# A hybrid trunk's Fourier layer: norm written by column halves, four modulation units placed behind a branch, the first w_fnet unit split earlier, sums placed ahead of the rests

## The chip, the cores and the metric

One core of one Trainium2 chip runs the program. The metric is device time in microseconds (us) of one execution, as the median of several runs. Engines are named as in the profile: PE is TensorE (PEld its weight loads), DVE is VectorE, ACT is ScalarE, POOL is GpSimd, SP issues the large loads.

## What is computed

The reference is one step of a two-layer trunk over 384 tokens of width 1024: 128 prompt tokens and 256 latent tokens. Each layer is a mixer followed by a hierarchical mixture of 16 experts. The mixer of layer 0 is convolution and attention; the mixer of layer 1, which matters here, is Fourier mixing:

```python
def fourier_mix(h, w):
    z = h.astype(jnp.float32).reshape(B, L, N_FOURIER_GROUPS, D // N_FOURIER_GROUPS)
    f = jnp.fft.fftn(z, axes=(1, 3), norm='ortho').real.astype(h.dtype).reshape(B, L, D)
    return f @ w
```

There are 4 groups of 256 channels, and the transform runs over the tokens of a pass and the channels of a group. Its input is h = rms_norm(y) * gain * (1 + scale) + shift, where shift, scale and the output gate come from a modulation product, SiLU(c) @ w_mod, of which each layer needs six rows of 1024.

## The kernel before

Every engine has a program of its own, written out by hand; they meet in semaphores, and the order on an engine is the order in the code. SP issues the large loads in one queue into a ring of six raw slots of 1 MB: 48 units of w_mod (L433, "plain" units 0 to 47), the units of w_in, w_out and w_fnet, and the expert weights. A load waits until the slot's last user has released it (L386).

**End of layer 0.** The gathered expert rows are summed into y on DVE (L1951 to L1958). TensorE adds the last two experts in `late_all` (L1107) and then runs modulation units 40 to 47 in `last_plain` (L1118), all inside an If on the largest expert count (L1124). Its Else (L1127 to L1160) holds a long program for overflowing experts, which these inputs don't take. Units 46 and 47 go into the slots of units 40 and 41 (L476), the four w_fnet units into those of 42 to 45 (L478), and the first two expert loads of layer 1 into those of 46 and 47. When the sums of squares are there, POOL makes the reciprocal root (L531) and DVE runs `norm(2)` (L1663): for each of three token tiles a product and an addition over 1024 columns. ACT copies the last modulation row out of PSUM (L1249) and stores it; POOL makes the next modulation set of it in `finish(3)` (L551), whose last product (L570) TensorE transposes at the start of the projection (L770).

**The Fourier transform.** For each group q of 256 channels TensorE runs `stage1(q)` (L975, the transform over tokens, 6 products) and `stage2(q)` (L987, over channels, 6 products), in the order 0, 1, then stage 2 of q behind stage 1 of q + 1. Between them ACT and DVE each copy half of stage 1's result into P (`p_out`, L1405 and L1847). After stage 2, ACT copies the odd part (`odd_out`, L1212), DVE makes sum and difference of even and odd part (`sum_difference`, L1852) into one of two buffers, ACT rounds them to the high part in six copies (`f_hi`, L1219), and DVE makes the low part by six subtractions, the rests of the group (`f_lo`, L1858).

**The projection.** `project(WF, 1)` (L765) multiplies high and low parts with w_fnet's four units, each split into a high part by ACT (`split`, L1187) and a low part by DVE (`rest`, L1619). It waits for all low parts (L1009), starts with the transpose of the modulation set, and needs the first unit's rest; the other units' splits and rests follow behind the groups. ACT's order of the layer is L1409 to L1423 and DVE's L1865 to L1880:

```python
p_out(0); p_out(1); odd_out(0); p_out(2); f_hi(0); odd_out(1); p_out(3); f_hi(1); split(WF)   # ACT
odd_out(2); f_hi(2); odd_out(3); f_hi(3)
p_out(0); p_out(1); sum_difference(0); p_out(2); f_lo(0); sum_difference(1); p_out(3); f_lo(1)   # DVE
rest(WF); sum_difference(2); f_lo(2); sum_difference(3); f_lo(3); rest(WF + 1); rest(WF + 2)
```

The experts of layer 1 follow behind the projection and the routing; experts 2 to 13 stand in a loop of six passes (L1084).

Of the kernel before, what the change touches and what calls it, by code (L numbers as in the profile page):

```python
# [19 lines left out]
TB = 3  # L20
# [16 lines left out]
WIN, WOUT, WF, END = 0, 10, 14, 18  # L37
# [125 lines left out]
def build(nc, x_prompt, x_sample, cache_k, cache_v, c, c_ctx, w_mod, b_mod, norm1_g, norm2_g, w_in_even,  # L163
# [8 lines left out]
    with ctx:  # L172
# [149 lines left out]
        s_cbp, s_shl, s_cb = sem("shift_logits_then_spread"), sem("shift_logits_copied"), sem("logit_offsets")  # L322
        s_yc, s_yt, s_yT, s_sqc = sem("y_chunk"), sem("y_transposed"), sem("y_T"), sem("sq_chunk")
        s_hj = sem("h_gained")
        s_lgT, s_lgc = sem("logits_T"), sem("logits_T_copied")
        s_mx = sem("largest_count")
        s_rg, s_re, s_sel, s_cum, s_route = sem("gate_in"), sem("gate_exp"), sem("selected"), sem("counted"), sem("routed")
# [391 lines left out]
        def _(pe):  # L719
# [128 lines left out]
            for l in range(2):  # L848
# [119 lines left out]
                    project(WOUT, 0)  # L968
                else:

                    pe.wait_ge(s_h, 9)
                    pe.wait_ge(s_pev, 9)
                    pe.wait_ge(s_iota, 32)

                    def stage1(q):  # L975
                        if q >= 2:
                            pe.wait_ge(s_Pa, 4 * (q - 1))
                            pe.wait_ge(s_Pd, 4 * (q - 1))
                        for jj in range(2):
                            dc = slice(256 * q + 128 * jj, 256 * q + 128 * jj + 128)  # L980
                            b = 2 * (q % 2) + jj
                            mm(ps[:, b, 0:128], h[:, 0, dc], dftt[:, 0:128], True, True)
                            mm(ps[:, b, 128:384], h[:, 1, dc], dftt[:, 128:384], True, False)
                            last = mm(ps[:, b, 128:384], h[:, 2, dc], dftt[:, 384:640], False, True)
                        last.then_inc(s_s1, 1)
# [129 lines left out]
                    late(2, 1).then_inc(s_oc, 1)  # L1115

                O = OV[l]
                def last_plain():  # L1118
                    if l == 0:
                        pe.wait_ge(s_gu, 2)  # L1120
                        for q in range(40, 48):
                            plain(q, 4 + q // 44)

                with pe.If(cnt < CAP + 1):  # L1124
                    late_all()
                    last_plain()
                with pe.Else():  # L1127
                    for b in (1, 2, 3):
                        with pe.Fori(0, NE) as e:
                            n0 = NE * (b - 1)  # L1130
                            pe.wait_ge(O["g"], e * 16 + 16 * (n0 + 1))
                            v = xg[0:CAP, :].rearrange("p (c k) -> p k c", k=8)
                            for k in range(8):
                                last = nc.tensor.transpose(ps[:, k // 4, 128 * (k % 4):128 * (k % 4) + CAP], v[:, k, :], cst[0:CAP, 0:CAP])
                            last.then_inc(O["tp"], 1)
                            pe.wait_ge(O["xt"], e + (n0 + 1))
                            for u in range(6):
                                if u == 4:
                                    pe.wait_ge(O["hid"], e + (n0 + 1))
                                    v = hid[0:CAP, :].rearrange("p (c k) -> p k c", k=4)  # L1140
                                    for k in range(4):
                                        last = nc.tensor.transpose(ps[:, 4, 128 * k:128 * k + CAP], v[:, k, :], cst[0:CAP, 0:CAP])
                                    last.then_inc(O["htp"], 1)
                                    pe.wait_ge(O["ht"], e + (n0 + 1))
                                pe.wait_ge(O["w"][u % 2], e * 48 + 16 * (3 * n0 + u // 2 + 1))
                                if u < 4:
                                    w = wov[:, u % 2, :].rearrange("p (k n) -> p k n", k=4)
                                    for k in range(4):
                                        kk = 4 * (u % 2) + k
                                        last = mm(ps[0:CAP, 2 + u // 2, :], xTo[:, kk, 0:CAP], w[:, k, :], kk == 0, kk == 7)  # L1150
                                else:
                                    w = wov[:, u % 2, :].rearrange("p (k n) -> p k n", k=2)
                                    for k in range(2):
                                        kk = 2 * (u - 4) + k
                                        for o in range(2):
                                            last = mm(ps[0:CAP, 5 + o, :], hTo[:, kk, 0:CAP], w[:, k, 512 * o:512 * o + 512], kk == 0, kk == 3)
                                last.then_inc(O["u"], 1)
                    pe.wait_ge(O["y"], 6 * NE)
                    late_all()
                    last_plain()  # L1160

        def overflow_act(act, l):
            O = OV[l]
# [22 lines left out]
        def _(act):  # L1186
# [71 lines left out]
            for l in range(2):  # L1258
# [140 lines left out]
                else:  # L1399
                    router_in(1)  # L1400
                    squares(0)
                    rows(7, 4)
                    rows(8, 5)
                    def p_out(q):
                        act.wait_ge(s_s1, q + 1)  # L1405
                        for dst, src in p_parts(q, 0):
                            nc.scalar.activation(dst, src, ACT.Copy).then_inc(s_Pa, 1)

                    p_out(0)  # L1409
                    p_out(1)  # L1410
                    odd_out(0)
                    p_out(2)
                    f_hi(0)
                    odd_out(1)
                    p_out(3)
                    f_hi(1)
                    split(WF)
                    odd_out(2)
                    f_hi(2)
                    odd_out(3)  # L1420
# [189 lines left out]
        def _(dve):  # L1610
# [52 lines left out]
            def norm(j):  # L1663

                dve.wait_ge(s_rstd, j + 1)
                dve.wait_ge(s_par, 32 * j)
                for t in range(TB):
                    cond = min(t, 1)
                    link(nc.vector.scalar_tensor_tensor(out=h[:, t, :], in0=y[:, t, :], scalar=small[:, 3 + t:4 + t],
                                                        in1=par[:, 1, cond, :], op0=ALU.mult, op1=ALU.mult))  # L1670
                    nc.vector.tensor_tensor(h[:, t, :], h[:, t, :], par[:, 0, cond, :], ALU.add).then_inc(s_h, 1)

            def project(g0):

# [45 lines left out]
            for l in range(2):  # L1720
# [122 lines left out]
                else:  # L1843
# [6 lines left out]
                            nc.vector.tensor_copy(dst, src).then_inc(s_Pd, 1)  # L1850

                    def sum_difference(q):  # L1852
                        dve.wait_ge(s_oz, 2 * q + 2)
                        even = ps[:, 4 + 2 * (q % 2), 0:HALF]
                        nc.vector.tensor_tensor(sd[:, q % 2, 0, :], even, oz[:, q % 2, :], ALU.add).then_inc(s_sd, 1)
                        nc.vector.tensor_tensor(sd[:, q % 2, 1, :], even, oz[:, q % 2, :], ALU.subtract).then_inc(s_sd, 1)

                    def f_lo(q):  # L1858
                        for i, ((dst, src), (hi, _)) in enumerate(zip(f_parts(q, hTl), f_parts(q, hTh))):
                            dve.wait_ge(s_fh, 6 * q + (i + 1 if i < 2 else 6))  # L1860
                            if i == 4:
                                dve.wait_ge(s_fl, 6 * q + 4)
# [1 line left out]

                    p_out(0)  # L1865
                    p_out(1)
                    sum_difference(0)
                    p_out(2)
                    f_lo(0)
                    sum_difference(1)  # L1870
                    p_out(3)
                    f_lo(1)
                    rest(WF)
                    sum_difference(2)
                    f_lo(2)
                    sum_difference(3)
                    f_lo(3)
                    rest(WF + 1)
                    rest(WF + 2)
# [153 lines left out]
```

## Time and profile before

| what | us |
|---|---|
| median of three runs (963.15 to 964.05) | 963.57 |
| the profiled execution | 957.66 |
| its span, first to last instruction | 955.8 |
| PE busy | 834.9 |
| DVE busy | 400.5 |
| ACT busy | 204.6 |
| POOL busy | 317.9 |

Busy times are shares of the profiled execution's span. The mean granted clock of TensorE over the span is 0.949 of full speed. Idle time of an engine is put down to what released the engine last; "issue" is time in which it waited for nothing that the profile shows.

### The profile page before, as it was taken

How to read it: one execution, taken by the hardware profiler on the slowest of the kernel's cores; microseconds unless marked ns; L12 is line 12 of the kernel's file. 1: busy time of each engine (PE TensorE's matmuls, PEld its weight loads, DVE VectorE, ACT ScalarE, POOL GpSimd, SP SyncE). 2: the span in 40 equal slices, each digit the busy share in tenths (PEclk: the TensorE clock that was granted, in tenths of full speed). 3: DMA queues.
4: the chain of work that ended last, by engine and by line, in shares of the span. 5: the costliest groups of instructions: out<-in, count | busy, mean ns of one | idle time of the engine just before them, and what ended most of it. 6: DMA issues, size and time to landing. Idle time of an engine off the chain costs nothing.

```text
span 955.8 us, 27528 instructions
## 1 busy us (share of the span) xinstructions
PE 834.9 (87%) x12258; PEld 624.1 (65%) x12258; DVE 400.5 (42%) x671; ACT 204.6 (21%) x430; POOL 317.9 (33%) x345
## 2 busy tenths in 40 slices
PE   3699997768959999999999857895999999999991
PEld 1598883438836677777777635892567777777770
DVE  1559599856373412121112365527432212121326
ACT  2454227643220001000000124412010001010021
POOL 3327654240023342434352312001424342524231
PEclk8899999889979999999999979897999999999996
DMA  9993888788289999999999996307899999999951
GB/s 359 304 381 113 302 301 346 274 279 332 108 332 356 412 414 414 417 417 412 416 410 412 403 365 245 106 28 310 339 397 415 409 417 415 415 413 415 411 188 68
DMA packets 79099, 317.12 MB, mean 332 GB/s; under 512 B 15971, under 2 KB 30711, under 8 KB 53936
## 3 DMA queue, kind: packets, MB, share of 16 engines
q1 hardware_dynamic: 56256, 272.12, 71.9%
q0 software_dynamic: 17120, 40.19, 11.5%
q10 hardware_dynamic: 5648, 3.75, 1.3%
q8 instruction: 55, 0.90, 0.4%
q14 instruction: 20, 0.16, 0.0%
HBM read 304.76 MB, written 22.71 MB: 343 GB/s over the span
## 4 chain that ended last, share of the span: by engine, by line
PE 66%; DVE 13%; DMA 10%; ACT 5%; issue 3%; ACTq 1%; POOL 0%; SPq 0%; DVEq 0%; POOLq 0%
PE ps L721 65%; DMA raw<-in_w_in_even 4%; DMA raw<-in_w_mod 4%; DVE conv L1758 4%; DMA wrow<-wcd 2%; DVE L L1622 2%; ACT H L1195 1%; ACT pA L1354 1%; ACT prod L1310 1%; PE ps L779 1%; DVE share L1923 1%; ACTq L1252 1%; ACT hTh L1227 1%; ACT pB L1354 0%; ACT cat L1377 0%
## 5 line engine op out<-in xcount | busy, mean ns | idle before, releaser
L721 PE MATMUL ps<-wring,xT 128*32 128x256 f32 x6144 | 338.2, 379 | 5.8 <-DVE xT L1898 3.3
L721 PEld LDWEIGHTS ps<-wring,xT 128*32 128x32 f32 x6144 | 237.6, 110 | 100.6 <-DVE xT L1898 4.2
L721 PE MATMUL ps<-wring,hT 128*32 128x256 f32 x3072 | 172.5, 379 | 1.9 <-issue 1.9
L675 POOL DMA_INDIRECT ysl<-yrow,stab x84 | 83.8, 998 | 250.4 <-ACT yrow L1443 223.7
L721 PEld LDWEIGHTS ps<-wring,hT 128*32 128x32 f32 x3072 | 120.7, 110 | 47.4 <-issue 2.8
L1905 DVE TENSOR_TENSOR hid<-ps,sg 128x384 f32<-128x384 f32 x32 | 17.8, 556 | 283.3 <-ACT sg L1437 283.3
L721 PE MATMUL ps<-H,hTh 128*128 128x256 f32 x336 | 98.3, 293 | 1.4 <-DVE zpad L1770 1.4
L667 POOL DMA_INDIRECT xg<-xs,stab x84 | 85.7, 1021 | 37.9 <-issue 32.8
L721 PE MATMUL ps<-H,hTl 128*128 128x256 f32 x336 | 95.8, 285 | 0.0
L721 PE MATMUL ps<-L,hTh 128*128 128x256 f32 x336 | 95.8, 285 | 0.0
L1437 ACT ACTIVATE sg<-ps 128x384 f32<-128x384 f32 x32 | 15.7, 491 | 338.9 <-PE ps L721 338.9
L721 PE MATMUL ps<-raw,cS 128*32 128x256 f32 x768 | 55.9, 430 | 28.3 <-DMA raw<-in_w_mod 26.2
L1758 DVE SCALAR_TENSOR_TENSOR conv<-zpad,cw,conv 128x399 f32<-128x399 f32 x90 | 73.3, 866 | 0.4
L721 PEld LDWEIGHTS ps<-H,hTh 128*128 128x128 f32 x336 | 65.2, 194 | 4.3 <-issue 2.1
L1898 DVE STREAM_TRANSPOSE xT<-xg 128x768 f32<-128x768 f32 x28 | 44.6, 1593 | 53.3 <-DMA xg<-xs,stab 53.3
L721 PEld LDWEIGHTS ps<-H,hTl 128*128 128x128 f32 x336 | 65.3, 194 | 0.0
L721 PEld LDWEIGHTS ps<-L,hTh 128*128 128x128 f32 x336 | 65.2, 194 | 0.0
L602 POOL TENSOR_TENSOR conv<-conv,prod 128x399 f32<-128x399 f32 x30 | 39.0, 1302 | 65.1 <-ACT prod L1310 55.1
L1443 ACT ACTIVATE yrow<-ps 128x768 f32<-128x768 f32 x32 | 26.0, 811 | 151.7 <-PE ps L721 151.7
L721 PEld LDWEIGHTS ps<-raw,cS 128*32 128x32 f32 x768 | 23.4, 119 | 51.9 <-DMA raw<-in_w_mod 20.9
L1622 DVE TENSOR_TENSOR L<-raw,H 128x2048 fp32r<-128x2048 f32 x18 | 42.4, 2365 | 24.3 <-ACT H L1195 24.2
L530 POOL TENSOR_SCALAR small<-small 128x3 f32<-128x3 f32 (+2 forms) x9 | 1.7, 188 | 143.5 <-DVE small L1882 104.8
(280 smaller groups left out, 839.6 us busy)
## 6 DMA issues: line engine op xcount, KB each, us to landing
wring<-in_w_gate_exp SPq DMA_DIRECT2D x64, 1024.0 KB, 11.8
wring<-in_w_up_exp SPq DMA_DIRECT2D x64, 1024.0 KB, 13.8
wring<-in_w_down_exp SPq DMA_DIRECT2D x64, 1024.0 KB, 16.3
raw<-in_w_mod SPq DMA_DIRECT2D x48, 1024.0 KB, 9.1
raw<-in_w_in_even SPq DMA_DIRECT2D x10, 1024.0 KB, 20.2
par<-modd POOLq DMA_DIRECT2D x10, 1024.0 KB, 9.6
raw<-in_w_out_even SPq DMA_DIRECT2D x4, 1024.0 KB, 13.9
raw<-in_w_fnet SPq DMA_DIRECT2D x4, 1024.0 KB, 17.0
```

The costliest lines, as they stand in the source:

```text
L602: nc.gpsimd.tensor_tensor(conv[:, 0, :], conv[:, 0, :], prod[:, tap % 2, :], ALU.add).then_inc(s_ptap, 1)
L667: pool.indirect_dma_start(out=xg3[e % 2][:, s, :], out_offset=None, in_=xs4, in_offset=bass.IndirectOffsetOnAxis(ap=stab[:, 16 * s + e:16 ...
L675: pool.indirect_dma_start(out=ysl4, out_offset=bass.IndirectOffsetOnAxis(ap=stab[:, 16 * s + e:16 * s + e + 1], axis=0), in_=yrow3[:, s, : ...
L721: return nc.tensor.matmul(out, a, b, start=start, stop=stop)
L779: last = nc.tensor.transpose(ps[:, bank, 128 * t:128 * t + 128], y[:, t, 128 * k:128 * k + 128], ident)
L1195: nc.scalar.activation(H[:, g % SPL, :], raw[:, ring(g) % RAW, :], ACT.Copy).then_inc(s_hi, 1)
L1437: nc.scalar.activation(sg3, hid_ps[:, :, 0, :], ACT.Silu).then_inc(s_sg, 1)
L1443: nc.scalar.activation(yrow15[:] if e + 1 == NE else yrow3, ps[:, 5:8, 0:256], ACT.Copy).then_inc(s_yev, 1)
L1622: nc.vector.tensor_tensor(L[:, g % SPL, :], raw[:, ring(g) % RAW, :], H[:, g % SPL, :].bitcast(f32), ALU.subtract).then_inc(s_lo, 1)
L1758: ins = nc.vector.scalar_tensor_tensor(out=conv[:, cc, :], in0=src, scalar=cw[:, cc, tap:tap + 1], in1=conv[:, cc, :], op0=ALU.mult, op1=A ...
L1898: nc.vector.transpose(xT[:, e % 2, :, :].rearrange("p s (k n) -> p s k n", k=8), xg3[e % 2].rearrange("p s (n k) -> p s k n", k=8)).then_i ...
L1905: nc.vector.tensor_tensor(hid3, hid_ps[:, :, 1, :], sg3, ALU.mult).then_inc(s_hid, 1)
```

## The change

Units 40 to 43 stay inside the If (and inside the Else), and units 44 to 47 follow behind both. The norm runs over columns 0 to 511 of all three tiles and then over 512 to 1023; a new semaphore counts the halves, stage 1 of group 0 waits for the first and stage 1 of group 2 for the second, and a one-column memset raises the old semaphore by three at the end. On ACT the split of the first w_fnet unit moves from behind `f_hi(1)` to behind `p_out(1)`; on DVE its rest moves to ahead of `sum_difference(0)`. DVE's sums of groups 2 and 3 move ahead of most of the rests of the group before, and they wait for the rests of the group two back.

```diff
-                    pe.wait_ge(s_h, 9)
+                    pe.wait_ge(s_hn, 1)
...
                     def stage1(q):
+                        if q == 2:
+                            pe.wait_ge(s_hn, 2)
...
-                def last_plain():
+                def last_plain(q0):
                     if l == 0:
                         pe.wait_ge(s_gu, 2)
-                        for q in range(40, 48):
+                        for q in range(q0, q0 + 4):
                             plain(q, 4 + q // 44)
                 with pe.If(cnt < CAP + 1):
                     late_all()
-                    last_plain()
+                    last_plain(40)
...
                     late_all()
-                    last_plain()
+                    last_plain(40)
+                last_plain(44)
...
                     p_out(0)
                     p_out(1)
+                    split(WF)
                     odd_out(0)
...
                     f_hi(1)
-                    split(WF)
                     odd_out(2)
...
-                for t in range(TB):
-                    cond = min(t, 1)
-                    link(nc.vector.scalar_tensor_tensor(out=h[:, t, :], in0=y[:, t, :], scalar=small[:, 3 + t:4 + t],
-                                                        in1=par[:, 1, cond, :], op0=ALU.mult, op1=ALU.mult))
-                    nc.vector.tensor_tensor(h[:, t, :], h[:, t, :], par[:, 0, cond, :], ALU.add).then_inc(s_h, 1)
+                for c in (slice(0, 512), slice(512, 1024)):
+                    for t in range(TB):
+                        cond = min(t, 1)
+                        link(nc.vector.scalar_tensor_tensor(out=h[:, t, c], in0=y[:, t, c], scalar=small[:, 3 + t:4 + t],
+                                                            in1=par[:, 1, cond, c], op0=ALU.mult, op1=ALU.mult))
+                        ins = nc.vector.tensor_tensor(h[:, t, c], h[:, t, c], par[:, 0, cond, c], ALU.add)
+                        if t == 2:
+                            ins.then_inc(s_hn, 1)
+                        else:
+                            link(ins)
+                dve.wait_ge(s_hn, 2)
+                nc.vector.memset(rt[:, 718:719], 0.0).then_inc(s_h, 3)
...
                     def sum_difference(q):
+                        if q >= 2:
+                            dve.wait_ge(s_fl, 6 * (q - 1))
                         dve.wait_ge(s_oz, 2 * q + 2)
...
-                    def f_lo(q):
+                    def f_lo(q, i0=0, i1=6):
                         for i, ((dst, src), (hi, _)) in enumerate(zip(f_parts(q, hTl), f_parts(q, hTh))):
+                            if not i0 <= i < i1:
+                                continue
...
                     p_out(0)
                     p_out(1)
+                    rest(WF)
                     sum_difference(0)
                     p_out(2)
                     f_lo(0)
                     sum_difference(1)
                     p_out(3)
-                    f_lo(1)
-                    rest(WF)
+                    f_lo(1, 0, 2)
                     sum_difference(2)
-                    f_lo(2)
+                    f_lo(1, 2, 6)
+                    f_lo(2, 0, 2)
                     sum_difference(3)
+                    f_lo(2, 2, 6)
                     f_lo(3)
```

## Rows read from the trace of the kernel before

**Rows 1.** Stretches: us, busy by engine PE, PEld, DVE, ACT, POOL, clock, DMA.

```profile
553.00:601.30 48.30, 28.71 (x224) 19.70 (x224) 27.96 (x62) 17.99 (x60) 8.26 (x15) 0.80 0.73 276
601.30:653.50 52.20, 48.92 (x365) 43.98 (x365) 23.56 (x37) 13.64 (x37) 3.28 (x5) 0.93 0.32 116
```

**Rows 2.** Chain that ended last, in order of time: start, us, what.

```profile
560.75 1.30 DVE h L1669
...
568.22 2.50 issue
...
601.30 0.34 PE ps L770
```

**Rows 3.** PE's timeline: start, us, instruction, count, idle time before and releaser.

```profile
553.08 5.39 PE L721 MATMUL ps<-raw,cS 128*32 128x256 f32 x96 [2.10 <-DVE y L1958]
561.00 1.50 PE L721 MATMUL ps<-raw,cS 128*32 128x256 f32 x16 [2.53 <-DMA raw<-in_w_mod]
564.32 1.93 PE L721 MATMUL ps<-raw,cS 128*32 128x256 f32 x16 [1.82 <-DMA raw<-in_w_mod]
570.72 6.55 PE L721 MATMUL ps<-dftt,h 128*128 128x128 f32 x23 [4.47 <-issue]
...
579.46 2.44 PE L721 MATMUL ps<-dftt,h 128*128 128x128 f32 x12
581.74 2.21 PE L721 MATMUL ps<-P,dftt 128*128 128x194 f32 x12
```

**Rows 4.** DMA queues, stretch 568 to 569: queue, kind, packets, MB, share of 16 engines.

```profile
q8 instruction: 1, 0.02, 6.7%
```

**Rows 5.** Stretches as in rows 1, for TensorE's granted clock (third figure from the right).

```profile
561.00:562.50 1.50, 1.50 (x16) 0.45 (x16) 1.47 (x2) 0.00 (x0) 0.00 (x0) 0.67 0.97 380
...
574.70:576.70 2.00, 2.00 (x12) 1.78 (x11) 0.75 (x4) 0.68 (x4) 0.83 (x2) 0.89 0.99 407
...
590.60:601.30 10.70, 0.01 (x1) 0.00 (x0) 7.28 (x17) 6.26 (x20) 0.00 (x0) 0.74 0.45 163
```

**Rows 6.** Timelines of ACT and DVE in the tail of the transform.

```profile
577.52 0.68 ACT L1407 ACTIVATE P<-ps 128x65 f32<-128x65 f32 x4 [1.50 <-PE ps L721]
581.94 0.68 ACT L1407 ACTIVATE P<-ps 128x65 f32<-128x65 f32 x4 [1.98 <-PE ps L721]
588.91 1.89 ACT L1195 ACTIVATE H<-raw 128x2048 fp32r<-128x2048 f32 x1
595.83 0.25 ACT L1217 ACTIVATE oz<-ps 128x127 f32<-128x127 f32 x1
...
590.83 2.29 DVE L1622 TENSOR_TENSOR L<-raw,H 128x2048 fp32r<-128x2048 f32 x1 [0.46 <-ACT H L1195]
593.04 0.35 DVE L1855 TENSOR_TENSOR sd<-ps,oz 128x194 f32<-128x194 f32 x1
597.12 0.34 DVE L1855 TENSOR_TENSOR sd<-ps,oz 128x194 f32<-128x194 f32 x1
```

**Rows 7.** ACT's timeline, the copy of the last modulation row.

```profile
566.32 0.39 ACT L1249 ACTIVATE mrow<-ps 128x256 f32<-128x256 f32 x1 [6.86 <-PE ps L721]
```

**Rows 8.** DVE's timeline: a product over 512 columns, and a one-column memset.

```profile
615.75 0.69 DVE L1706 TENSOR_TENSOR h<-y,par 128x512 f32<-128x512 f32 x1
...
648.25 0.06 DVE L1714 MEMSET rt<- 128x1 f32 x1
```

**Rows 9.** Load of w_fnet's second unit, line L402: ns, start; then time to landing.

```profile
L402 SPq DMA_DIRECT2D raw<-in_w_fnet x1: 341/341/341, 556.8 to 556.8; - x1
...
DMA to landing us min/median/max: 16.2/16.2/16.2
```

**Rows 10.** POOL's timeline, the last product of the next modulation set.

```profile
582.59 0.45 POOL L570 TENSOR_TENSOR mset<-mset,mgain 48x128 f32<-48x128 f32 x1
```

**Rows 11.** DMA queues, stretch 571 to 580, columns as in rows 4.

```profile
q8 instruction: 2, 0.03, 1.4%
```

**Rows 12.** DMA queues, stretch 735 to 890 (layer 1's experts), all queues.

```profile
q1 hardware_dynamic: 8251, 60.09, 94.3%
q0 software_dynamic: 2880, 4.13, 7.4%
q14 instruction: 1, 0.01, 0.0%
```

More of the change, by code:

```diff
@@ L324, in build @@
         s_hj = sem("h_gained")
+        s_hn = sem("normed_half")
         s_lgT, s_lgc = sem("logits_T"), sem("logits_T_copied")
```

## The prediction, made blind

> **What bounds the kernel now.** I read the table of stretches first, to find the stage that the change touches and what follows it. The Fourier stretch, from the last modulation products to the first product with w_fnet, is 48.30 us long, and TensorE is busy in only 28.71 us of it; in the 52.20 us of the output projection behind it TensorE is busy for 48.92 [rows 1]. So what the change can save lies in the first of the two, and whatever moves the start of the projection moves the rest along: it runs on TensorE alone, and the DMA share there is 0.32, so no transfer sets its pace.
>
> Next the chain of waits in order of time. The reader is to see two places in it. At 568.22 there are 2.50 us of "issue", in which nothing shown by semaphores is waited for, and at 601.30 the projection starts [rows 2]. TensorE's timeline shows the first place from the other side: units 40 to 45 run at 553.08 (16 instructions each, 5.39 / 6 = 0.90 us), unit 46 at 561.00 when its data land, unit 47 at 564.32 to 566.25, and then there are 4.47 us of idle time put down to "issue" before the first DFT product at 570.72 [rows 3]. In that gap one packet of the instruction queue arrives [rows 4]. Between the two stands only the end of the If, where TensorE jumps over the long Else. So I read the gap as the fetch of the code behind the branch; h is whole at 568.2, which is why the chain shows 2.50 and not 4.47.
>
> The clock matters for the prices. The engine idles from 558.47, and in 561.00 to 562.50 the granted clock is 0.67 of full on average: full until about 561.5, 3.0 us after the engine stopped, then 0.50, which is the 1.2 GHz of its two levels. After the start at 570.72 the mean of 574.70 to 576.70 is 0.89, so full clock (2.4 GHz) is back at about 575.1, 4.4 us of steady work later [rows 5]. Hence a modulation unit costs 0.90 at full and 1.93 at half clock [rows 3].
>
> The second place is the tail. TensorE idles from 590.60 on [rows 5]; the projection waits to 601.30 for the last of DVE's low parts. Between lie ACT's split of the first w_fnet unit at 588.91, its rest on DVE at 590.83, and only then the sums of group 2 at 593.04 and of group 3 at 597.12 [rows 6].
>
> **The change, part by part.** *Four units behind the branch.* Units 40 to 43 end at 553.08 + 4 x 0.90 = 556.7. The same gap of 4.47 puts unit 44 at 561.15. Units 46 and 47 have data at 561.00 and 564.32, and their loads hang on units 40 and 41, which do not move. Bounds: with full clock throughout, 45 ends at 562.95, 46 at 563.85, 47 at 564.32 + 0.90 = 565.2; with half clock throughout, four times 1.93 end at 568.9. I take the middle that the clock rows give: it falls about 559.7, returns 4.4 us after 561.15, at 565.55. Then 44 and 45 end at 565.0, 46 at 566.2 (0.55 us of it at half clock), 47 at 567.1. The copy of the last row on ACT starts 0.07 after the unit and takes 0.39 [rows 7], so TensorE may begin stage 1 at T0 = 567.6 (565.7 to 569.4), against 570.72, and at full clock if it has come back, since the units run straight into it.
>
> What is queued behind the gap: SP loads w_fnet's third and fourth unit into the slots of 44 and 45, now up to 7 us later, and the first two expert loads wait behind them for 46 and 47. The two w_fnet units are split only when all groups are done, near 590, so this costs nothing; if that cover went, each us of lateness would be one us of a later projection unit. The third expert load waits for the first rest and comes some 15 us earlier.
>
> *The norm by halves.* Now three pairs take 560.75 to 568.2, 2.48 a pair [rows 2, 8]. A half pair lies between 1.24 (exactly half) and 2.48 (no shorter). A product of 512 columns took 0.69 [rows 8], so I take 1.5 with its links: the first half is there at 565.2 (564.5 to 568.2), the second at 569.7 (568.2 to 575.6). The first is needed at T0, the second by stage 1 of group 2, after two stage 1 blocks of 2.28 (579.46 to 581.74) and a stage 2 of 2.21 [rows 3], at 574.4. Both are covered, by 2.4 and 4.7 us; at the upper bounds they cost 0.6 and 1.2. The closing memset (0.06, [rows 8]) delays only DVE's first copies, which are due at T0 + 2.5 = 570.1. Without the halves T0 would be 568.2: they give 0.6.
>
> *Start of the tail.* Copies of a group start 2.48 after its stage 1 (579.46 to 581.94) [rows 3, 6]. At full clock those of group 1 start at p1 = T0 + 2.28 + 2.48 = 572.4; today 577.52 [rows 6], 6.80 after the start, as the clock is low. That is 5.1 us earlier.
>
> *The reordering.* The split follows ACT's copies of group 1 (0.68), the rest comes 1.92 after the split's start (588.91 to 590.83) and the next sum 2.21 later (593.04) [rows 6]: the first sum at p1 + 4.8. Today there is nothing between, but also idle engines. From a sum to the next, with the whole of the six rests between, takes 4.08 (593.04 to 597.12); with the sums ahead of the rests, a sum needs only the odd part, whose second copy ends at 596.08, 3.04 behind the sum before it, so 3.08 [rows 6]. Groups 0 to 1 keep 4.08, 1 to 2 and 2 to 3 take 3.08 each, and from the last sum to the projection 4.18 (597.12 to 601.30) [rows 2, 6]. So the projection starts p1 + 4.8 + 4.08 + 6.16 + 4.18 = p1 + 19.2; today it is p1 + 23.78. The new waits on the finished low parts are on DVE's own work two groups back, over before each sum; behind them wait ACT's high copies, unharmed. The gain is 4.6 (bounds: 0, if every sum waits for all six rests anyhow, and no loss, since split and rest, 4.1, stand in the tail today as well; at most 8.7, if those 4.1 were free on top).
>
> TensorE's stage 2 of groups 2 and 3 waits for DVE's copies, which the moved rest makes late by some 2 us; stage 2 of group 2 is due at p1 + 9 and those copies end near p1 + 6.1. Unit 0 of w_fnet has landed: the second was issued at 556.8 and took 16.2, to 573.0 [rows 9], the first came before it, and the split asks at 573.1. The last product of the next modulation set ends at 583.04 [rows 10]; it hangs on the copy of [rows 7] and moves with it by about 1, still 7 us ahead of the projection.
>
> *Sum.* T0 = 567.6, p1 = 572.4, projection at 591.6 against 601.30: 9.7 us less, taken as 9.6. Between the last DFT product (near T0 + 17.7) and the projection TensorE idles 6.3 us; the stretch from 590.60 at 0.74 held full clock for 5.1 us [rows 5], so the projection starts at half clock as it does today. The profiled execution has 957.66 us (955.8 of span and 1.9 around it); by the sum it becomes 948.1. The three runs shown have a median 5.9 above that execution, and the gain is no share of it, so I take it off the median: 963.57 - 9.6 = **954.0**. Bounds of the steps: T0 = 565.7 gives 952.1, T0 = 569.4 gives 955.8, and with the norm's upper bounds 957.
>
> **The rivals.** *The clock stays up* (0.15). If the gap is shorter than 4.47, or the engine's level outlives it as it outlived the 2.5 us before 561.00, T0 is 565.7 and the time 952.1; against it, 3.0 us of idling sufficed once [rows 5].
>
> *The clock stays low* (0.10). The units come in pieces, as unit 47 does today, and full clock returns only once the DFT products run without a break: T0 = 569.4, two stage 1 blocks at 6.80, p1 = 576.2, projection at 595.4, 957.8. For it: today the two pieces at 561.00 and 564.32 did not bring the clock back. Against it: at half clock four units fill the time from 561.15 to 568.9 without a break. The Trainium skill (TensorE: Matmul & The Clock Gate, part 1) calls the throttled state the default, which activity releases. By that rule the moved gap speaks against the change, because it falls between units that run without one today; the trace agrees that a gap loses the clock.
>
> *A second fetch* (0.08). The Trainium skill (Runtime: NRT & Kernel Launch, Instruction fetch mechanics) says that a taken branch whose target is not loaded forces a DMA fetch of the target's page. If that page ended within the four units, stage 1 would wait for another: T0 + 4.5, a gain of 5.1, 958.5. Against it: between 571 and 580 two more code packets came while TensorE ran without a break [rows 3, 11].
>
> *The reordering gives nothing* (0.05): the moved rest holds DVE, and group 1 waits as long as it saves. Then 5.1 of the start is left, 958.5. A late w_fnet unit would do the same from 577.7 on; it lands by 573.0.
>
> *No change* (0.03): something else holds the projection to 601, such as the modulation set, which would have to come 17 us later.
>
> *Slower* (0.03): the code of layer 1's expert loop sits elsewhere in its pages, by the instructions of four units. If each of six passes had to fetch again at 4.47, that is 26.8 - 9.6 = 17.2 more, 980.8; it decides from 1.9 us a pass (11.5 / 6). Against it: from 735 to 890 the DMA shows no packet of the queue that brought TensorE's code, and one packet of 0.01 MB of another [rows 12].
>
> **How the numbers follow.** My forecast has 0.56, its own range is 952.1 to 957. A measurement of this kernel tells about 0.2%, 1.9 us, from no change. All but the last two rivals are faster by more, so faster 0.94, same 0.03, slower 0.03. The range runs from 951.6, just under the clock rival, to 957.8, the low clock; those three cases hold 0.81, and the second fetch, the useless reordering and the last two are the 2 in 10 left out.
>
> **What would show it.** Right: unit 44 follows a gap of 4 to 5 us behind unit 43, no gap before the first DFT product, which starts at 565.7 to 569.4; four copies, then split and rest, then the first sum some 4.8 behind the copies; sums 4.1, 3.1 and 3.1 apart; the projection at 590 to 595 on this trace's scale. Wrong: "issue" before stage 1 again, sums still 4 us apart, DVE idle for an H that waits on a DMA, stage 1 of group 2 waiting for the norm, or an expert stage that is no longer as long as now.

## The result, and the profile after

The kernel takes 950.41 us, the median of three runs (950.23 to 951.52), against 963.57 before: the ratio is 0.9866 [0.9848, 0.9884], or 13.2 us less. That is 3.6 us below the forecast of 954.0 and 1.2 below the lower end of the range, 951.6.

The profiled executions tell a smaller story: 957.66 before and 950.23 after, 7.4 apart. Three marks cut that difference up: the start of the norm on DVE, the first product of the projection, and the end of the span (955.8 before, 948.4 after).

| us | before | after | difference |
|---|---|---|---|
| span's start to the norm | 560.75 | 563.25 | +2.5 |
| norm to the first projection product | 40.55 | 31.55 | -9.0 |
| that product to the end | 354.50 | 353.60 | -0.9 |

All the code that the change edits runs in the second line, which is called the stage from here on; the tail is its last part, from the copies of group 1 to the projection. What leads up to the norm is not edited, so a comparison of absolute times would have hidden 2.5 us. Whether those 2.5 are chance is left open below. "norm+x" means x us after the norm's start.

TensorE's timeline after (start, duration, instruction, count, in brackets the idle time before it and its releaser) answers to [rows 3]:

```profile
555.57 3.66 PE L722 MATMUL ps<-raw,cS 128*32 128x256 f32 x64 [2.10 <-DVE y L1976]
564.01 4.48 PE L722 MATMUL ps<-raw,cS 128*32 128x256 f32 x48 [4.78 <-issue]
568.97 1.19 PE L722 MATMUL ps<-raw,cS 128*32 128x256 f32 x16 [0.47 <-DMA raw<-in_w_mod]
570.68 4.58 PE L722 MATMUL ps<-dftt,h 128*128 128x128 f32 x24 [0.53 <-issue]
575.10 2.21 PE L722 MATMUL ps<-P,dftt 128*128 128x194 f32 x12
...
594.80 0.34 PE L771 MATMUL ps<-cst,mset 48*128 48x48 f32 x1 [6.40 <-DVE hTl L1879]
```

The gap has moved from ahead of the first DFT product to ahead of unit 44: 4.78 us there, 0.53 ahead of stage 1. Unit 47 comes 0.47 late, for data. In the gap one packet of the instruction queue arrives, as in [rows 4]; this is the line for 561 to 563:

```profile
q8 instruction: 1, 0.02, 3.4%
```

Each of the 17 profiles of this document has one packet of this queue in its gap. The 24 products of the first two stage 1 blocks take 4.58, where before 23 of them took 6.55. Why shows in the stretches (length, busy time by engine with counts, granted clock as third figure from the right, DMA share, GB/s), which answer to [rows 1, 5]:

```profile
553.00:601.30 48.30, 34.01 (x277) 25.52 (x270) 36.58 (x75) 21.82 (x64) 8.26 (x15) 0.89 0.83 315
...
559.20:564.00 4.80, 0.03 (x4) 0.02 (x1) 2.45 (x5) 1.42 (x3) 1.95 (x4) 1.00 1.02 361
564.00:566.00 2.00, 1.99 (x20) 1.25 (x24) 1.90 (x3) 0.00 (x0) 0.00 (x0) 0.52 1.01 414
566.00:568.00 2.00, 2.00 (x28) 1.30 (x24) 1.93 (x4) 0.00 (x0) 0.00 (x0) 0.63 1.00 413
568.00:570.20 2.20, 1.68 (x28) 0.53 (x18) 2.10 (x4) 0.00 (x1) 0.00 (x0) 1.00 1.02 423
570.70:572.70 2.00, 2.00 (x11) 1.83 (x12) 1.49 (x3) 0.00 (x0) 0.00 (x0) 1.00 1.04 434
...
588.40:594.80 6.40, 0.00 (x1) 0.00 (x1) 4.78 (x16) 5.54 (x16) 1.51 (x2) 0.73 0.77 301
594.80:598.00 3.20, 3.20 (x14) 3.11 (x15) 3.03 (x2) 1.94 (x2) 0.00 (x0) 0.50 0.16 61
598.00:601.00 3.00, 3.00 (x26) 3.00 (x26) 2.15 (x4) 0.00 (x0) 0.00 (x0) 0.97 0.92 287
```

The granted clock stays at full through the whole gap and is at half for units 44 and 45. By the 0.63 of 566 to 568 full clock is back at about 567.5, so unit 46 has it, and stage 1 has it from its first product. The projection starts at half clock as before, but TensorE has idled 6.40 us and not 10.7 [rows 5], and from 3.2 us into it the clock is at 0.97. The same two stretches behind the start of the projection in the kernel before are these:

```profile
601.30:604.50 3.20, 3.19 (x14) 3.11 (x15) 2.79 (x2) 2.18 (x2) 0.00 (x0) 0.50 0.00 0
604.50:607.50 3.00, 3.00 (x21) 3.00 (x21) 2.38 (x4) 0.00 (x0) 0.00 (x0) 0.77 0.82 248
```

There it is still at 0.77, and 21 products are done where after has 26. At the clock shown that is an estimated 0.6 us (3.0 times 0.20) of the 0.9 in the last line of the table. The rest can't be told from the spread: in the three profiles of the unchanged kernel before, this last part takes 354.50 to 356.66.

The timelines of ACT and of DVE after answer to [rows 6, 8]:

```profile
573.13 0.68 ACT L1412 ACTIVATE P<-ps 128x65 f32<-128x65 f32 x4 [2.55 <-PE ps L722]
575.30 0.68 ACT L1412 ACTIVATE P<-ps 128x65 f32<-128x65 f32 x4 [1.50 <-PE ps L722]
575.84 1.93 ACT L1199 ACTIVATE H<-raw 128x2048 fp32r<-128x2048 f32 x1
```

```profile
567.06 0.69 DVE L1677 TENSOR_TENSOR h<-h,par 128x512 f32<-128x512 f32 x1
...
571.47 0.69 DVE L1677 TENSOR_TENSOR h<-h,par 128x512 f32<-128x512 f32 x1
...
577.81 2.29 DVE L1627 TENSOR_TENSOR L<-raw,H 128x2048 fp32r<-128x2048 f32 x1 [1.75 <-ACT H L1199]
580.02 0.35 DVE L1869 TENSOR_TENSOR sd<-ps,oz 128x194 f32<-128x194 f32 x1
584.09 0.34 DVE L1869 TENSOR_TENSOR sd<-ps,oz 128x194 f32<-128x194 f32 x1
587.22 0.36 DVE L1869 TENSOR_TENSOR sd<-ps,oz 128x194 f32<-128x194 f32 x1 [0.83 <-ACT oz L1221]
590.36 0.36 DVE L1869 TENSOR_TENSOR sd<-ps,oz 128x194 f32<-128x194 f32 x1 [0.73 <-ACT oz L1221]
...
594.33 0.41 DVE L1879 TENSOR_TENSOR hTl<-sd,hTh 1x254 fp32r<-1x254 f32 x1 [0.15 <-issue]
```

The two norm halves end at 567.75 and 572.16 (norm+4.5, norm+8.9). The split stands right behind the copies of group 1, the rest and the first sum follow, and the sums come 4.07, 3.13 and 3.14 apart: the last two wait for ACT's second odd copy, not for the rests. From the copies of group 1 (575.30) to the projection there are 19.50 us, against 23.78 before.

The chain that ended last, in order of time (start, us, what), answers to [rows 2]:

```profile
557.57 11.36 DMA raw<-in_w_mod
568.97 1.19 PE ps L722 x16
570.15 0.53 issue
570.68 13.44 PE ps L722 x72
584.14 0.68 ACT P L1412 x4
```

It no longer runs over the code fetch: the 2.50 of "issue" ahead of stage 1 are 0.53, and what it follows back is the load of unit 47.

### The profile page after: what moved, and what is told of

Its sections match the earlier page's. It is cut to its first block, busy times and chain, and to the rows that moved or that the text cites. A ratio compares the mean times of both kernels' runs of the same rounds, so it can differ in the third digit from the quotient of the medians.

```text
span 948.4 us, 27538 instructions
## 1 busy us (share of the span) xinstructions
PE 835.3 (88%) x12258; PEld 625.4 (66%) x12258; DVE 402.1 (42%) x678; ACT 204.6 (22%) x430; POOL 318.0 (34%) x345
## 4 chain that ended last, share of the span: by engine, by line
PE 72%; DVE 10%; DMA 9%; ACT 5%; issue 2%; ACTq 0%; SPq 0%; POOL 0%; DVEq 0%; POOLq 0%
PE ps L722 71%; DMA raw<-in_w_mod 4%; DMA raw<-in_w_in_even 3%; DVE conv L1770 2%; DMA wrow<-wcd 2%; DVE L L1627 1%; ACT pA L1358 1%; ACT prod L1314 1%; ACT H L1199 1%; PE ps L780 1%; DVE share L1941 1%; ACT hTh L1231 1%; ACT pB L1358 0%; ACTq L1256 0%; ACT cat L1381 0%
## 5 line engine op out<-in xcount | busy, mean ns | idle before, releaser
L1923 DVE TENSOR_TENSOR hid<-ps,sg 128x384 f32<-128x384 f32 x32 | 17.8, 555 | 282.8 <-ACT sg L1442 282.8
L1199 ACT ACTIVATE H<-raw 128x2048 fp32r<-128x2048 f32 x18 | 34.2, 1915 | 63.2 <-DMA raw<-in_w_in_even 46.0
## 6 DMA issues: line engine op xcount, KB each, us to landing
wring<-in_w_gate_exp SPq DMA_DIRECT2D x64, 1024.0 KB, 13.2
```

What stands on the lines that cost most here:

```text
L1199: nc.scalar.activation(H[:, g % SPL, :], raw[:, ring(g) % RAW, :], ACT.Copy).then_inc(s_hi, 1)
L1923: nc.vector.tensor_tensor(hid3, hid_ps[:, :, 1, :], sg3, ALU.mult).then_inc(s_hid, 1)
```

## The experiments

The theories weighed here are, in short, that the moved gap and the reordered sums earn what the forecast gave them; that one of the two earns it all; that other transfers (the router's, later the gate's) hold up unit 47 and with it the gain; and that the time of either kernel varies between executions by more than the forecast allowed. Ratios are to runs of the kernel before beside the experiment, with a 95% interval; "less" is worked out from the ratio.

**The kernel before, unchanged, twice.** No edit.

> The kernel before, unchanged, timed against itself. Theory A (the change is worth 9 to 10 us, as its own stage shows, and the rest of the measured 13.2 lies between the three runs of before, at 963.15 to 964.05, and its profiled execution at 957.66): no difference, under 1 us, and single runs of one and the same kernel that spread over some us between calls. Theory B (the change is worth 13.2 us and the profiled execution of before was an odd one): no difference, and all runs near 963.6.

> The kernel before, unchanged, in the same call. Theory E: 0.998 to 1.004 with a spread of 6 us or more, and a median that differs by 1 us or more from the 964.1 of the first such run. Theory F: a spread under 2 us around 963.6.

Measured: 1.0018 [0.9994, 1.0043] and 0.9999 [0.9974, 1.0025], medians 964.07 and 962.19, with runs from 957.1 to 968.67. Apart from these 24, the kernel before has 81 runs beside the experiments, in four groups on four chips. They go from 957.09 to 970.24, with medians by group of 962.02, 961.33, 961.94 and 960.93, so the spread lies within each group and not between the chips. The shown median of three, 963.57, and the profiled 957.66 are two draws from this spread: 957.66 is lower than all but five of the 81. In the first profile TensorE's timeline shows the gap in its old place behind a unit 47 that came later than in [rows 3]:

```profile
565.63 1.94 PE L721 MATMUL ps<-raw,cS 128*32 128x256 f32 x16 [2.14 <-DMA raw<-in_w_mod]
572.14 7.61 PE L721 MATMUL ps<-dftt,h 128*128 128x128 f32 x24 [4.58 <-issue]
```

From the norm to the projection these two profiles take 43.46 and 41.70, against 40.55 in the pair above, and from there to the end 355.64 and 356.66. So even the stage differs by 2.9 between executions of one kernel.

**The whole change, twice.** No edit.

> The whole change, timed against the kernel before on one chip in turns. Theory A: 9 to 10 us below the kernel before of this call (about 0.990). Theory B: 13 us below (about 0.9865).

> The whole change once more, in another call. Theory E (13.2 us came of setting three runs of one call against three of another, while runs of one kernel spread over some 10 us; the change is worth 7 to 9): 0.989 to 0.995 of the kernel before in this call, single runs between 949 and 960. Theory F (the change is worth 13 us, and the calls so far were disturbed): 0.985 to 0.988.

Measured: 0.9917 [0.9887, 0.9947], median 954.5 of nine runs (951.79 to 959.73), 8.0 less; and 0.9891 [0.986, 0.9921], median 952.94 of six (947.41 to 955.84), 10.5 less (the medians differ by 7.5 and 9.0). All 15 have a median of 954.1. In the second one's profile the stage takes 31.93, in the first one's 36.77. TensorE's timeline of the first shows why:

```profile
564.12 4.46 PE L722 MATMUL ps<-raw,cS 128*32 128x256 f32 x48 [4.74 <-issue]
572.04 1.93 PE L722 MATMUL ps<-raw,cS 128*32 128x256 f32 x16 [3.46 <-DMA raw<-in_w_mod]
574.52 6.08 PE L722 MATMUL ps<-dftt,h 128*128 128x128 f32 x24 [0.55 <-issue]
...
600.16 0.34 PE L771 MATMUL ps<-cst,mset 48*128 48x48 f32 x1 [6.43 <-DVE hTl L1878]
```

The same timeline of the second has all four units in one piece:

```profile
563.82 6.68 PE L722 MATMUL ps<-raw,cS 128*32 128x256 f32 x64 [4.60 <-issue]
571.03 4.58 PE L722 MATMUL ps<-dftt,h 128*128 128x128 f32 x24 [0.53 <-issue]
```

Where unit 47's data come 3.46 late, the engine idles, falls to half clock (a unit at 1.93, the DFT products at 6.08) and stage 1 starts 3.3 later (norm+11.13 against norm+7.80): the "clock stays low" case in one execution of a kernel whose two other profiles escape it.

**The branch alone.** The norm, the split and the sums as before.

```diff
-                    last_plain()
+                    last_plain(40, 44)
...
-                    last_plain()
+                    last_plain(40, 44)
+                last_plain(44, 48)
```

> Only the four units go behind the branch; norm, split and sums stay. Theory A: the copies of group 1 come 4.7 us sooner after the norm's start (16.8 before, 12.1 in the changed kernel), the tail from them to the projection stays at 23.8, so 4.5 to 5 us faster, and TensorE's gap stands before unit 44. Rival (the code fetch has nothing to do with the branch and comes before the first DFT product wherever the branch ends): the gap of 4.5 stays ahead of stage 1 and nothing is gained.

Measured: 0.9942 [0.9914, 0.9971], 5.6 less. The profile caught a late unit 47 here too (its last data at norm+8.8): the copies of group 1 start at norm+17.8, where 12.1 was expected, and the stage, 41.55, shows no gain. The ten timed runs do. The tail is the old one, 23.79, with the sums of the last two groups 4.08 apart on DVE:

```profile
596.43 0.35 DVE L1856 TENSOR_TENSOR sd<-ps,oz 128x194 f32<-128x194 f32 x1
...
600.51 0.34 DVE L1856 TENSOR_TENSOR sd<-ps,oz 128x194 f32<-128x194 f32 x1
```

**All but the branch.** The eight units stay inside; halves, split and sums as in the change.

```diff
-                    last_plain(40)
+                    last_plain()
...
-                    last_plain(40)
-                last_plain(44)
+                    last_plain()
```

> The change without the branch part: halves of the norm, the earlier split and the sums ahead of the rests, with all eight units inside the If. Theory A: stage 1 still starts some 10 us after the norm's start because of the gap behind the branch, so the halves give nothing; the tail from the copies of group 1 to the projection is 19.3 to 19.5 instead of 23.8, so 4 to 5 us faster. Rival (stage 1 waits for the norm): the halves start stage 1 by 2 us sooner and 6 to 7 us are gained.

Measured: 0.997 [0.9947, 0.9994], 2.9 less. The tail has its full gain, 19.50, while stage 1 stands behind the gap as before, at norm+10.51, 1.6 after the second half of the norm:

```profile
571.28 6.58 PE L722 MATMUL ps<-dftt,h 128*128 128x128 f32 x24 [4.74 <-issue]
```

So each part alone is faster, the branch by 5.6 (interval 2.8 to 8.3) and the rest, by its profile the tail, by 2.9 (0.6 to 5.1); no single part earns it all. They add up to 8.5, where the whole measured 8.0 and 10.5.

**The norm whole.** The change without its halves, in one execution and then in four more. The edit is shown against the changed kernel.

```diff
-                    pe.wait_ge(s_hn, 1)
+                    pe.wait_ge(s_h, 9)
...
-                        if q == 2:
-                            pe.wait_ge(s_hn, 2)
...
-                for c in (slice(0, 512), slice(512, 1024)):
...
+                for t in range(TB):
```

> The whole change with the norm as before. The whole norm ends 7.5 after its start and the units end at 6.9 or later, with 0.5 for the copy: stage 1 starts at 7.5 at the soonest, where the whole change has 7.4 and 11.1. Theory: the halves give 0 to 0.1 us. Rival (they give what the prediction had, 0.6): the first DFT product comes 0.6 later after the end of the units than the 0.5 of the whole change. The tail is 19.5.

> The whole change with the norm as before, timed. Theory: the halves give nothing, the time is that of the whole change in this call within 2 us. Rival (they give 0.6 to 1.5): it lies above the whole change by that, which the spread would hardly show; the profile would, with stage 1 starting on DVE's norm in it.

Measured: 949.35 in the one execution; 0.9871 [0.9844, 0.9897] in the four runs, with 0.9891 [0.986, 0.9921] for the whole change beside them. The timelines of TensorE and of DVE in the first show stage 1 waiting for the norm, but no longer than the units want:

```profile
565.79 1.38 PE L721 MATMUL ps<-raw,cS 128*32 128x256 f32 x16 [0.80 <-DMA raw<-in_w_mod]
567.70 4.58 PE L721 MATMUL ps<-dftt,h 128*128 128x128 f32 x24 [0.53 <-DVE h L1672]
```

```profile
566.12 1.22 DVE L1672 TENSOR_TENSOR h<-h,par 128x1024 f32<-128x1024 f32 x1
```

The units end at 567.17, and 0.53 behind them stage 1 starts, the same step as after (0.53). The whole norm ends at norm+7.45 and stage 1 follows 0.36 later, at norm+7.81; after had norm+7.43. So the halves can give up to 0.4 where the units are early, nothing where they are late, and no measurable time.

**Sums behind all six rests.** The change with the sums in their old places, split and rest early; one execution.

```diff
-                        if q >= 2:
-                            dve.wait_ge(s_fl, 6 * (q - 1))
...
-                    f_lo(1, 0, 2)
+                    f_lo(1)
                     sum_difference(2)
-                    f_lo(1, 2, 6)
-                    f_lo(2, 0, 2)
+                    f_lo(2)
                     sum_difference(3)
-                    f_lo(2, 2, 6)
                     f_lo(3)
```

> The whole change with DVE's sums behind all six rests as before; split and rest of the first w_fnet unit stay early. Sums then lie 4.1 apart throughout: the tail from the copies of group 1 to the projection is 4.7 + 3 x 4.1 + 4.2 = 21.1 to 21.2, 1.6 to 1.7 more than with the change. Rival (the sums' move gives the whole saving): 23.8.

Measured: 954.44, and a tail of 21.11. DVE's timeline has the last two sums 4.06 apart again:

```profile
588.60 0.34 DVE L1866 TENSOR_TENSOR sd<-ps,oz 128x194 f32<-128x194 f32 x1
592.66 0.34 DVE L1866 TENSOR_TENSOR sd<-ps,oz 128x194 f32<-128x194 f32 x1
```

So of the tail's 4.28 the sums' places give 1.6 and the early split with its rest 2.7. The tail repeats well: 23.78 or 23.79 in all six profiles with the old order, 19.26 to 19.68 in all ten with the whole of the new one.

**The router's load later.** The load of layer 1's router weights, 64 KB, waits for the end of layer 0's routing, in the change and in the kernel before.

```diff
-                    router_in(1)
...
+                if l == 0:
+                    router_in(1)
```

> The whole change, and the two router loads of layer 1 (64 KB in pieces of 64 bytes) issued on ACT after layer 0's routing instead of before layer 1's norm. Theory C (what starts stage 1 now is the last part of modulation unit 47, held up on a DMA engine that the router pieces keep busy): the units end 5 to 5.7 after the norm's start instead of 6.9 and 10.6, the projection starts at 30 to 31 instead of 31.6 and 36.8, and the kernel is 10 to 13 us below the one before. Rival D (the wide loads of the gate and w_fnet hold it up): the units still end at 7 to 11 and the time is that of the whole change, about 8 below.

> The kernel before with the router loads moved in the same way, nothing else. Theory C: unit 47 ends 3.7 to 4.5 after the norm's start (5.5 and 7.5 now), the 4.5 of code fetch follow it, the projection starts at 38.5 to 40 (40.6 and 43.5 now): 1 to 4 us faster. Rival D: no difference.

Measured: 0.9923 [0.9893, 0.9953] and 1.002 [0.9998, 1.0043], no better than the change and the kernel before. TensorE's timeline of the first has the units in one piece, yet they start only at norm+1.63 and end at norm+8.05:

```profile
566.36 6.42 PE L722 MATMUL ps<-raw,cS 128*32 128x256 f32 x64 [3.96 <-issue]
```

The second's profile does have the shorter stage that theory C wanted, 38.96, but its twelve runs are no faster. The router's load is not what costs the time.

**The gate's load later.** The first gate load of layer 1 on the POOL queue moves behind the parameters of the layer's second half; in the change, in the kernel before, and in the change together with the router's.

```diff
+                if l == 1:
+                    load_gate(2)
...
-                    pool.wait_ge(s_y, 2)
-                    load_gate(2)
```

> The whole change, with layer 1's first gate load (1 MB on POOL's queue) issued behind the set of the second half of the layer instead of just ahead of layer 1's norm. Theory G (that load runs from 2 to 10 us after the norm's start, takes some 38% of the DMA engines, and holds the last pieces of modulation unit 47): unit 47's data are there 1 to 3.5 after the norm's start, the units end at 7 to 8 in every profile, set by half clock, and the slow cases with 8.6 to 8.8 are gone: 952 or less in the median, spread below 6 us, 9.5 to 12 below the kernel before. Rival (the last pieces lag for another reason): data up to 8.8, spread as before, 8 to 10 below.

> The kernel before with the gate load moved in the same way and nothing else. Theory G: unit 47 ends at 4 to 5 instead of 5.5 to 7.5 after the norm's start, the code fetch follows, 1 to 3 us faster than the kernel before. Rival: no difference.

> The whole change with both the gate load and the router loads out of the stretch. Theory G: as with the gate load alone, within 1 us. Rival (both loads share the blame): another 1 to 3 us faster, and unit 47's data at 1 to 1.5.

Measured: 0.9916 [0.9886, 0.9945], 1.0016 [0.9994, 1.0037] and 0.9916 [0.9889, 0.9944]: no gain from either move. The last data of unit 47 came at norm+4.6, norm+3.4 and norm+3.7, later than theory G had them in the two changed kernels. None of the three profiles caught a landing beyond norm+5, but three are too few to tell. What holds the last pieces of unit 47 stays open.

**Only two units behind the branch.** So that unit 46, not 44, pays for the gap.

```diff
-                    last_plain(40)
+                    last_plain(40, 46)
...
-                    last_plain(40)
-                last_plain(44)
+                    last_plain(40, 46)
+                last_plain(46, 48)
```

> The whole change, but with only units 46 and 47 behind the branch and 40 to 45 inside it. The gap of 4.2 to 4.9 follows unit 45, so unit 46 starts 2.3 after the norm's start; two units at half clock end at 6.2, or 1.9 after unit 47's data (3.4 to 8.8 in the runs so far). Theory: where the data come early, stage 1 starts at 6.7 instead of 7.4 to 8.6, and the kernel is 0 to 1.5 faster than the whole change. Rival (the clock decides, and the longer idle time before unit 46 costs stage 1 its full clock): stage 1's two blocks take 6.5 and more, and nothing or a loss comes of it.

Measured: 0.9921 [0.9897, 0.9945]; the whole change beside it has 0.9891 [0.986, 0.9921]. TensorE's timeline:

```profile
554.68 5.39 PE L722 MATMUL ps<-raw,cS 128*32 128x256 f32 x96 [2.10 <-DVE y L1975]
564.60 1.93 PE L722 MATMUL ps<-raw,cS 128*32 128x256 f32 x16 [4.53 <-issue]
567.42 1.94 PE L722 MATMUL ps<-raw,cS 128*32 128x256 f32 x16 [0.89 <-DMA raw<-in_w_mod]
569.91 6.19 PE L722 MATMUL ps<-dftt,h 128*128 128x128 f32 x24 [0.55 <-issue]
```

Two units end as early as four (stage 1 at norm+7.55), but they come in two pieces at half clock, and the DFT products behind them take 6.19 instead of 4.58. With four units behind the branch the products take 4.58 in the seven profiles in which unit 47 waits at most 0.8 us for its data, and 6.08 to 6.63 in the three in which it waits 2.5 to 3.5: there four units do not bring full clock to stage 1 either. Nothing tried here was measurably faster than the change itself.

## Why the prediction missed

**The step that failed is the last of the sum:** "The three runs shown have a median 5.9 above that execution, and the gain is no share of it, so I take it off the median", together with "A measurement of this kernel tells about 0.2%, 1.9 us, from no change". That treats 963.57 as the base to within 2 us and lets only the bounds of the trace widen the range. The runs showed a base of 957.09 to 970.24 with a median of 961.9 over 81, and a changed kernel of 947.41 to 959.73 with a median of 954.1 over 15. If three runs are drawn at random from each, the two medians of three differ by 5.1 to 11.3 in 8 draws of 10. The 13.2 shown at the top splits as 1.7 (963.57 against 961.9), 7.8 (961.9 against 954.1) and 3.7 (954.1 against 950.41). That 954.0 lies beside 954.1 is two errors that cancel: the base 1.7 too high, the gain 1.8 too large. Taken off the profiled execution, the forecast was 948.1, and the profile after has 950.23.

The spread does not account for all of the miss. Medians of three drawn from the changed kernel's 15 runs lie between 952.0 and 955.8 in 8 draws of 10, and a difference of 13.2 or more comes in 3 of 100. So a range with the spread in it would have been wider and more honest, and 950.41 would still have lain near its end.

**The moved gap** went as forecast in kind: it stands ahead of unit 44, and stage 1 starts at norm+7.43. The terms were a little short. The forecast has 4.47 for the gap and norm+6.85 for the start of stage 1; measured are 4.78 and norm+7.43, as unit 44 starts at norm+0.76 instead of norm+0.40. In the other two profiles of the whole change stage 1 starts at norm+7.80 and norm+11.13, the last beyond the forecast's upper bound of norm+8.65 (569.4). The sum took unit 47's data as there at 564.32, norm+3.6, because one execution had them there; in these three profiles the last of them come at norm+5.7, norm+2.5 and norm+8.6. So the start of stage 1 is the term that makes the gain too large: it came 0.6 to 4.3 later than forecast, in one profile by late data, in another by a longer half clock (the four units took 6.68 in one piece, where 5.95 were worked out). The middle that was chosen for the clock (half for two units, then full) is what the profile shows, but not by the path of the sum: that had it fall 3.0 us after the engine stopped and return 4.4 after unit 44 started, and in the profile after it fell 4.8 after the stop, as unit 44 started, and returned after 3.5. That the two agree in the end is partly luck. The Trainium skill (TensorE: Matmul & The Clock Gate, part 1) has throttling as the default, which activity releases; the stretches at 0.52, 0.63 and 1.00 agree, and so does the kernel with two units, whose unit 46 takes 1.93 and whose DFT products take 6.19.

**The halves** were given 0.6; the norm as a whole shows at most 0.4, and no time. **The start of the tail** was to be at norm+11.65 and is at norm+12.05, **the tail** 19.2 and is 19.50: the sums at 4.07, 3.13 and 3.14 are the forecast 4.08 and twice 3.08, and the last one to the projection takes 4.44 for 4.18. **The projection** was to start at norm+30.85 and starts at norm+31.55; the stage gains 9.0 where 9.7 were worked out. In the profile after, all these sizes lie within the bounds of the steps, and they make the time longer, not shorter, so none of them is why 950.41 lies below the range.

**The covers** held. SP's w_fnet loads now issue over 9.53 us from 558.48, and the projection loses nothing by it. The third expert load comes at norm+16.9 instead of norm+32.4, 15.5 earlier. The last product of the modulation set ends at norm+22.8 against norm+22.3, 8.7 us ahead of the projection.

**The rivals.** The low clock, given 0.10, does happen, in three of the ten profiles with four units behind the branch, each time with a late unit 47; the price there was larger than the rival had it, as stage 1 starts at up to norm+11.34 and not at norm+8.65. The second fetch did not come: 0.53 ahead of stage 1. The Trainium skill (Runtime: NRT & Kernel Launch, Instruction fetch mechanics) has a taken branch with an unloaded target wait for a fetch; of that the trace shows the one gap that moved, and no second. The reordering gives 4.28 in the tail, the early split and rest included. The rest of layer 1 did not get slower: from the projection to the end 353.60 against 354.50.

**What stays open:** why the three runs of the changed kernel came in at 950.23 to 951.52, all below the lowest of the first repeat's nine, 951.79; of medians of three drawn from the 15 only 3 in 100 are as low as 950.41. That may be chance, or something may have differed between these runs and the later ones; nothing here tells the two apart. Also open is what makes layer 0 end anywhere from 559.2 to 565.1 (the norm's start in 17 profiles). In the six profiles with all eight units inside the If the norm starts at 561.3 on average, in the eleven with units behind it at 563.3. The code of layer 0 ahead of the norm is the same in both, and whether the change delays it or this is chance is not shown; a delay of that size would take back part of the stage's 9.0. And open is what holds unit 47's last pieces.

## What to carry to other kernels

Before a range is set, ask how far the base itself is known: where the profiled execution and the median of the runs differ by 5.9 us, that difference is a sample of the spread and belongs in the range on both sides. The same holds for a landing time read from one execution, when the sum hangs on it. Compare two profiles from an event common to both, stage by stage, and only then their totals. When a code fetch behind a branch can't be removed, put work behind it that has to wait for data anyway, enough of it that the clock is back when the critical work starts.

## What the runs showed of the hardware

The gap behind the branch appears in all 17 profiles, with 3.96 to 5.04 us and one packet of the instruction queue in it, ahead of whatever TensorE does first behind the branch. A one-core kernel of 960 us varies by 13 us over 81 runs, while its tail repeats to within 0.01 (23.78 or 23.79 in six profiles); the spread enters in layer 0 (norm's start 559.2 to 565.1), in the wait for unit 47 and behind the projection (353.6 to 357.3). Of unit 47's load, which reports its landing in 16 parts, half are there by norm+0.7 to norm+2.0 in the 17 profiles, 15 by norm+1.3 to norm+4.2, and the last between norm+2.5 and norm+8.8: it is one part that comes late. The router's 64 KB took 11.7 us to land in the profile after and 34.5 in the first of the whole change.
